# The last stage's expert rows, requested inside the expert block at its end

### Which function is being tuned?

```python
h = layer_norm(ALPHA * x + merged @ w_o, ln1_g, ln1_b)
# per token: one group by argmax, in it the top 2 of 8 experts, weights pw (32 experts in all)
for g in range(N_GROUPS):
    wg = comb * (gsel == g)[:, None]
    hg = silu(einsum('td,edf->tef', xt, w_expert_gate[g])) * einsum('td,edf->tef', xt, w_expert_up[g])
    out = out + einsum('tef,efd->td', hg * wg[:, :, None], w_expert_down[g])
y = layer_norm(ALPHA * h + out, ln2_g, ln2_b)
```

### What does the change do?

After its last weight load, in the main pass, SyncE waits for the last expert's down product and for all scatters, and then requests the sample rows and the 16 halves of the 8 tiles, still in the expert block. `finish` doesn't request them any more. Its two kinds of semaphores and the sample rows' tile are now made by `build`, and that tile lies in the storage of `attnT`. If lists longer than 128 make the loop run, its expert block first waits for these loads, and after the loop they are made again (`load_expert_rows_again`).

```diff
--- before.py
+++ after.py
@@ -1570,6 +1570,10 @@
                 sp.dma_start(w_gu[j][:], ins["w_gate_up"][bass.ds(e, 1)]).then_inc(w_in[j], 16)
                 sp.dma_start(w_dn[j][:], ins["w_down"][bass.ds(e, 1)]).then_inc(w_in[j], 16)
 
+            if not loaded:
+                sp.wait_ge(keep["few_in"], 16)
+                for t in range(NT):
+                    sp.wait_ge(keep["pairs_in"][t], 32)
             for j in range(loaded, W_BUFS):
                 if j >= 2:
 
@@ -1586,6 +1590,11 @@
 
                     sp.wait_ge(down, (i * W_BUFS + (j - W_BUFS)) * 2 + 2)
                     load(i * W_BUFS + j, j)
+            if loaded:
+                sp.wait_ge(down, 2 * N_EXPERTS)
+                for j in range(2):
+                    sp.wait_ge(stored[j], 16 * N_EXPERTS // 2)
+                load_expert_rows(sp, keep, scratch, keep["few_in"], keep["pairs_in"])
 
         @block.gpsimd
         def _(pool):
@@ -1707,6 +1716,28 @@
             staggered(dve, N_EXPERTS, [(1, multiply), (0, read_rows), (2, read_down)], W_BUFS)
 
 
+def load_expert_rows(sp, keep, scratch, few_in, pairs_in):
+    HALF = P // 2
+    sp.dma_start(keep["few"], scratch["pair_out"][:, SEQ:SEQ + N_SAMPLE, :].rearrange("w n d -> n w d")).then_inc(few_in, 16)
+    for t in range(NT):
+        rows = scratch["pair_out"][:, t * P:(t + 1) * P, :].rearrange("w (j q) d -> w q j d", j=2)
+        for which in range(2):
+            sp.dma_start(keep["quads"][t // 2][which * HALF:(which + 1) * HALF, t % 2 * 2:t % 2 * 2 + 2, :],
+                         rows[which]).then_inc(pairs_in[t], 16)
+
+
+def load_expert_rows_again(nc, keep, scratch):
+    with nc.cleanup_on_exit(), nc.Block() as block:
+        few_in, pairs_in = nc.alloc_semaphore("few_again"), [nc.alloc_semaphore(f"pairs_again{t}") for t in range(NT)]
+
+        @block.sync
+        def _(sp):
+            load_expert_rows(sp, keep, scratch, few_in, pairs_in)
+            sp.wait_ge(few_in, 16)
+            for t in range(NT):
+                sp.wait_ge(pairs_in[t], 32)
+
+
 def finish(nc, ins, outs, keep, scratch):
 
     HALF = P // 2
@@ -1718,8 +1749,7 @@
             return nc.alloc_semaphore(name)
 
         ident, weights, h, ln2, minus_half = (keep[n] for n in ("ident", "weights", "h_rows", "ln2", "minus_half2"))
-        quads = [w[:].rearrange("p k n -> p (k n)").rearrange("p (r n) -> p r n", n=D) for w in keep["w_gate_up"]]
-        few = sb("f_few", [N_SAMPLE, 2, D])
+        quads, few, few_in, pairs_in = (keep[n] for n in ("quads", "few", "few_in", "pairs_in"))
         mover = sb("f_mover", [P, NT, 2])
         both = sb("f_both", [P, HALF])
         spread = sb("f_spread", [P, NT, 2, HALF])
@@ -1730,8 +1760,6 @@
         z = [sb(f"f_z{j}", [P, D]) for j in range(2)]
         ps = ctx.enter_context(nc.psum_tensor("ps_finish", [P, 8, 512], F32))
 
-        few_in = sem("f_few_in")
-        pairs_in = [sem(f"f_pairs_in{t}") for t in range(NT)]
         swapped = sem("f_swapped")
         spread_ready = sem("f_spread_ready")
         summed = sem("f_summed")
@@ -1753,12 +1781,6 @@
 
         @block.sync
         def _(sp):
-            sp.dma_start(few[:], scratch["pair_out"][:, SEQ:SEQ + N_SAMPLE, :].rearrange("w n d -> n w d")).then_inc(few_in, 16)
-            for t in range(NT):
-                rows = scratch["pair_out"][:, t * P:(t + 1) * P, :].rearrange("w (j q) d -> w q j d", j=2)
-                for which in range(2):
-                    sp.dma_start(quads[t // 2][which * HALF:(which + 1) * HALF, t % 2 * 2:t % 2 * 2 + 2, :],
-                                 rows[which]).then_inc(pairs_in[t], 16)
             for i, t in enumerate(order):
                 n = rows_of(t)
                 for c in range(2):
@@ -1903,6 +1925,10 @@
         for j in range(W_AHEAD, W_BUFS):
             keep["w_gate_up"].append(sb(f"w_gate_up{j}", [P, KC, 2 * F]))
             keep["w_down"].append(sb(f"w_down{j}", [P, F // P, D]))
+        keep["quads"] = [w[:].rearrange("p k n -> p (k n)").rearrange("p (r n) -> p r n", n=D) for w in keep["w_gate_up"]]
+        keep["few"] = keep["attnT"][:].rearrange("p k n -> p (k n)")[0:N_SAMPLE, 0:2 * D].rearrange("p (w n) -> p w n", w=2)
+        keep["few_in"] = whole.enter_context(nc.semaphore("few_rows_in"))
+        keep["pairs_in"] = [whole.enter_context(nc.semaphore(f"pairs_in{t}")) for t in range(NT)]
         read_lists(nc, keep, scratch, 0, "main")
         experts(nc, ins, keep, scratch, loaded=W_AHEAD, tag="main")
 
@@ -1911,6 +1937,7 @@
             with nc.Fori(1, (longest + (P - 1)) // P) as chunk:
                 read_lists(nc, keep, scratch, chunk, "rest")
                 experts(nc, ins, keep, scratch, loaded=0, tag="rest")
+            load_expert_rows_again(nc, keep, scratch)
         finish(nc, ins, outs, keep, scratch)
```

### Where does the old version spend its time?

One profiled execution on the slowest core, in us unless ns is written; L12 is line 12 of the kernel. 1 busy time (PEld: TensorE's weight loads), 2 busy tenths in 40 slices (PEclk: granted clock), 3 DMA queues, 4 the chain that ended last, 5 costly groups with the idle time before them and its releaser, 6 DMA issues. The chain is left out here.

```text
span 1630.8 us, 18041 instructions
## 1 busy us (share of the span) xinstructions
PE 1479.0 (91%) x5625; PEld 808.3 (50%) x5625; DVE 734.1 (45%) x1660; ACT 287.5 (18%) x622; POOL 288.9 (18%) x372
## 2 busy tenths in 40 slices
PE   7999998799959999999899799999469999999944
PEld 3555554244436666666577564555334444444411
DVE  0010114388888889742557643566411111111128
ACT  0010102212121111111465300000011111111102
POOL 2333300023320000200243000011111111111103
PEclk9999995799979999999899999999679999999977
DMA  7121100131031211110232196001069999998739
GB/s 261 60 75 48 62 17 13 55 124 39 26 131 64 91 67 58 67 59 27 79 105 72 51 347 254 26 26 39 13 247 355 340 349 341 345 348 341 279 77 253
DMA packets 64133, 229.57 MB, mean 141 GB/s; under 512 B 15090, under 2 KB 28402, under 8 KB 54730
## 3 DMA queue, kind: packets, MB, share of 16 engines
q1 hardware_dynamic: 47034, 190.79, 32.8%
q0 software_dynamic: 17040, 38.00, 6.7%
HBM read 197.77 MB, written 39.36 MB: 145 GB/s over the span
## 5 line engine op out<-in xcount | busy, mean ns | idle before, releaser
L594 PE MATMUL ps_gate<-arena,w_gate 128*128 128x344 f32 x768 | 230.6, 458 | 6.1 <-DMA arena<-in_x_all 6.1
L1621 PE MATMUL main_ps_experts<-w_gate_up,main_e_rowsT 128*128 128x512 f32 x512 | 226.9, 596 | 1.2 <-DVE main_e_rowsT L1693 1.2
L171 PE MATMUL acc<-w_qkvi,xT 128*128 128x512 f32 (+1 forms) x512 | 202.3, 556 | 0.0
L594 PEld LDWEIGHTS ps_gate<-arena,w_gate 128*128 128x128 f32 x768 | 145.8, 192 | 84.9 <-DMA arena<-in_x_all 5.8
L736 DVE TENSOR_SCALAR_CACHE_REDUCE spare<-score,bound 128x384 bf16<-128x384 f32 (+2 forms) x198 | 174.2, 942 | 15.7 <-DVE bound L762 15.4
L1621 PEld LDWEIGHTS main_ps_experts<-w_gate_up,main_e_rowsT 128*128 128x128 f32 x512 | 95.4, 191 | 110.0 <-issue 110.0
L171 PEld LDWEIGHTS acc<-w_qkvi,xT 128*128 128x128 f32 x512 | 97.2, 191 | 99.4 <-issue 88.9
L551 PE MATMUL ps_gate<-arena 128*128 128x512 f32 x288 | 128.6, 603 | 10.9 <-DMA arena<-in_w_uv 6.4
L1334 PE MATMUL ps_merge<-w_o,mergedT 128*128 128x512 f32 x288 | 130.9, 614 | 2.9 <-DVE mergedT L1398 1.5
L1648 PE MATMUL main_ps_experts<-w_down,main_hiddenT 128*128 128x512 f32 x256 | 115.3, 593 | 0.5 <-ACT main_hiddenT L1673 0.5
L1698 DVE TENSOR_TENSOR main_hidden<-main_hidden,main_ps_experts 128x256 f32<-128x256 f32 x32 | 13.5, 421 | 220.2 <-ACT main_hidden L1668 220.2
(11 more groups left out here) (254 smaller groups left out, 1650.5 us busy)
## 6 DMA issues: line engine op xcount, KB each, us to landing
w_gate_up<-in_w_gate_up SPq DMA_DIRECT2D x32, 2048.0 KB, 8.7
w_down<-in_w_down SPq DMA_DIRECT2D x32, 1024.0 KB, 11.8
w_gate<-in_w_gate SPq DMA_DIRECT2D x8, 1280.0 KB, 6.0
w_gate_up<-pair_out SPq DMA_DIRECT2D x16, 512.0 KB, 18.9
w_qkvi<-in_w_qkvi SPq DMA_DIRECT2D x8, 930.0 KB, 14.8
xT<-in_x_tiles SPq DMA_DIRECT2D x9, 512.0 KB, 4.7
arena<-in_x_tiles SPq DMA_DIRECT2D x9, 512.0 KB, 3.3
h_rows<-in_x_rows SPq DMA_DIRECT2D x9, 512.0 KB, 6.0
```

Source lines behind the costliest of these rows:

```text
L171: mm = nc.tensor.matmul(acc[b][:, 0:c1 - c0], x[j][:, k, :], w[:, k, c0:c1], start=(k == 0), stop=(k == KC - 1))
L594: mm = nc.tensor.matmul(ps[:, SETS[at % 2][which], 0:n], w_gate[j][:, which * KC + k, :], right[:, k, c0:c0 + n], start=(k == 0), stop=(k ...
L1621: mm = nc.tensor.matmul(ps[:, GU, :], rowsT[j][:, k, :], w_gu[jw][:, k, :], start=(k == 0), stop=(k == KC - 1))
```

### What were the times without the change?

| | us |
|---|---|
| median of 3 runs | 1631.53 |
| profiled execution, its own time | 1632.7 |
| span of its trace | 1630.8 |
| PE busy | 1479.0 (91%) |
| DVE busy | 734.1 (45%) |
| ACT busy | 287.5 (18%) |
| POOL busy | 288.9 (18%) |

### Faster or slower?

Run time went up by 0.61%.

| | us |
|---|---|
| before, median of 4 runs | 1632.14 (1630.61 to 1633.02) |
| after, median of 4 runs | 1641.78 (1639.20 to 1644.87) |
| ratio after to before | 1.0061, 95% interval 1.0041 to 1.0080 |
| profiled execution after, its own time and its span | 1639.2 and 1637.7 |

The kernel became 9.6 us slower by the medians. In the two traces the last scatter of the expert block is issued at different moments (1566.85 before, 1564.59 after), which the change doesn't touch, since nothing that it moves runs earlier. Over the traces of the eight kernels in this document that moment lies anywhere between 1562.6 and 1570.9 us, so the spans of two single traces (6.9 us apart here) can't be compared to a microsecond.

What follows compares the result with a forecast made beforehand. The last stage was taken to bound the kernel: late pair loads, then VectorE's pace. The last addition 8.7 us later gave 1631.5 + 8.7 = 1640.2, plus a little for code fetch: 1640.5 us, range 1634 to 1646.

Steps and rivals of the forecast that it cites:

- First request 7.0 us earlier: Start of the last stage's loads: SyncE requests once the scatters have landed, near 1570.3 instead of 1577.32, 7.0 us earlier.
- SyncE busy with requests to about 17.8 us after the scatter: End of the expert block: the requests take 14.3 us, until about 1584.6, and hold every engine until then.
- From the last request to VectorE's first copy, 7.1 us as before: Block end to last stage: the road keeps its 7.1 us, so VectorE's first copy comes at about 1591.7, 14.5 us later.
- VectorE's preparation and the sample tile, 10.95 us: Start of the last stage: this VectorE work keeps its 10.95 us, so the first full tile is added at 1602.6.
- a little for code that is fetched while the loads run: Last stage: a small unitemised addition for code fetched during the loads, on top of the 1640.2 us sum.
- The wait for rows disappears, and VectorE runs at 3.98 us a tile: Last stage: early tiles' rows have landed, so VectorE sets the pace; seven more tiles at 3.98 us end at 1630.5.
- The other side, that only SyncE is held and the time is 1626 us: Rival: other engines start the last stage at 1577, rows come 7 us earlier, time 1626; chance of faster 0.09.

### Why the prediction came out right, with two of its terms wrong

The forecast was 1640.5 us, slower by about 9; measured were 1641.78 us, slower by 9.6. The main cause is the one it named: the 17 requests now stand inside the expert block, and the block cannot end before SyncE has sent them. VectorE's first work of the last stage came 20.38 us after the issue of the last scatter instead of 10.30. With only 7 requests left in the block it came at 10.67, with 13 at 13.84, and with all of them put back at the head of the last stage at 10.29, where the kernel took 1632.51 us against 1633.64 of the kernel before (ratio 0.9989, 0.9971 to 1.0007). Everything else that the change moved, the storage and the semaphores, costs nothing that can be told from that interval.

The sum from the two traces, all counted from the last scatter's issue, ends at VectorE's last addition:

| step | before | after | difference |
|---|---|---|---|
| to VectorE's first copy | 10.30 | 20.38 | +10.08 |
| from there to TensorE's first matmul | 3.72 | 8.83 | +5.11 |
| from there to the last addition | 40.82 | 34.94 | -5.88 |
| in all | 54.84 | 64.15 | +9.31 |

Point by point:

- **First request 7.0 us earlier.** Measured 7.2 us. Right.
- **SyncE busy with requests to about 17.8 us after the scatter (1584.6 in the trace of before).** Measured 18.0 (1582.57 in its own trace). Right, though in part by luck: the forecast took 14.3 us for all requests where the trace of before has 15.7, from 1577.32 to 1593.06. It took the last request at 0.6 us, and the row gave up to 2.07. After the change they took 14.7.
- **From the last request to VectorE's first copy, 7.1 us as before.** This step failed: the time from the end of the hold to the stage's start was mis-sized. It took 2.40 us (1582.57 to 1584.97). The 7.1 us of before held GpSimd's drain of 5.28 us, which in the kernel after ran from 1568.0 on, beside SyncE's requests. I read a stretch between two events as a fixed road and didn't ask which engine was working in it. The copy was forecast at 24.85 us after the scatter's issue and came at 20.38.
- **VectorE's preparation and the sample tile, 10.95 us, and "a little for code that is fetched while the loads run".** This term failed too. The little was 0.3 us in the forecast and 5.1 us on the chip. First copy to first full tile took 15.98 us (1584.97 to 1600.95). TensorE's first matmul, on which VectorE's preparation hangs, came 8.83 us after the copy instead of 3.72. With the same requests bringing a sixteenth of the bytes it came after 2.92 us; with the bytes as they are but without the branch ahead of the stage, in the same moment as the copy. The trace names the instruction: TensorE's branch past the loop for long lists took 9.36 us, where it had taken 3.87 us before the change and took 3.46 us with a sixteenth of the bytes; the same branch took the other four engines 45 to 56 ns each time. So for the added 5 us both are needed, TensorE's branch and channels that are full of pair rows. That it waits for its code is the reading of two more facts: instruction packets move at 1590 us, 3 to 4 us before the matmul at 1593.80, and without the branch none move there at all. The profile doesn't say for which engine they are.
- **The wait for rows disappears, and VectorE runs at 3.98 us a tile.** Right: 27.79 us for seven tiles, 3.97 each, and from TensorE's first matmul to the last addition 34.94 us instead of 40.82.
- **The other side, that only SyncE is held and the time is 1626 us.** It fell: SyncE's last request was out at 1582.57, and every engine began its first work behind the block, the read of the longest list's count, at 1583.7 to 1583.8.

The two misses have opposite signs, 4.5 us too much and about 5 us too little. That the total came out within 1.3 us is luck; that the kernel became slower, and by the hold, is not. With the first alone mended the forecast would have been 1636 us, with the second alone about 1645.

The Trainium skill, page "Runtime: NRT & Kernel Launch", section "Instruction fetch mechanics", says that "Branching breaks sequential prefetch" and that a jump beyond what is loaded has to fetch its target by DMA before the engine can go on. By that rule TensorE's long branch is the wait for its code, and the runs agree: 8.83 us of lateness behind VectorE's first copy with the branch, none without it.

What stays open: why TensorE's branch takes 5.5 us more under load, and why TensorE's alone is long. It isn't how many requests stood in the block: the lateness was 8.76, 8.82 and 8.83 us with 7, 13 and 17 of them. Nor is it the moving of the instruction packets, which took 3.7 us of channel time together against 2.3 us with idle channels; most of the wait is ahead of them. And the 5.28 us of GpSimd's drain were only seen, never taken away.

### What carries over to other kernels?

A request moved ahead of a barrier is paid by everyone behind it: 17 requests (0.3 us for the first, 0.6 to 2.1 us for the others) cost 10 us of everybody's start, to bring 8.4 MB 7.2 us earlier to an engine that could only save 5.9 us of waiting. What fits under a wait that is there anyway is nearly free (seven requests under GpSimd's drain moved the first copy by 0.4 us), so move at most as many as that, and look for the gain: here the time didn't change by it. And before filling the channels ahead of a branch, look how long each engine's sequencer sits in it: with seven requests and no branch the kernel took 1625.93 us, ratio 0.9950 (0.9930 to 0.9969); with seven requests and the branch 1631.94, no better than before. The kernel before without its branch was not measured, so the two runs don't say what early requests are worth by themselves. And read the record of the branch itself: idle time that is put down to nothing (10.05 us of "issue" in the chain) was there one instruction with its duration.

### What did the runs show of the hardware?

- TensorE's sequencer took 9.30 to 9.36 us for the branch past the loop with the channels full (three kernels), and 3.46 to 3.87 us with the channels idle when it began or with light loads (three kernels). The same branch took each other engine 45 to 56 ns in all six.
- So VectorE was not late in the same way: its first two operations ran 2.4 us after SyncE's last request in the changed kernel, 8.8 us ahead of TensorE's first matmul.
- Instruction packets moved behind the branch, within 2 us of its start with idle channels and about 6 us after it with full ones. Without the branch none moved from 1560 to 1601 us.
- A read of the count into a register took 0.32 to 0.56 us an engine and didn't change with full channels (TensorE 0.48 and 0.49 us).
- GpSimd's drain at the end of the expert block took 5.28 us in every trace, whatever stood around it.
- A pair request took SyncE 0.61 us as a rule, but up to 2.15 us for the last ones of sixteen in the changed kernel (2.92 us at most in any kernel); with a sixteenth of the bytes sixteen took 10.43 us instead of 14.36.
